# Sparse attention of a two-block transformer: rounds of one head of each group, gates applied to the outcome, all merges behind the attention

## The diff under test

The compressed branch is computed for all eight heads of a query block at once (`few_...`). The selected and windowed branches go in 32 rounds; a round is one head of each group, whose queries and keys lie on the two halves of the partitions. One VectorE instruction adds the distances to the scores and takes their maximum; the slope is moved out of it, into the scale of the queries (divided by it) and the scale of the exponential. The probabilities are turned and applied as they come; the two heads' outcomes go to the two halves of a PSUM bank's partitions. The reciprocal times the gate is spread over the bank by small matmuls and multiplied into the outcome, and the branches are added in SBUF. All 24 merges follow the attention. Cut to its core (the old units' functions, which are removed, stand above):

```diff
     nsa_hi = tiles(place("nsa_hi", 4 * TX, F32R, at=at_a(5)), TX)
     nsa_lo = tiles(place("nsa_lo", 4 * TX, F32R, at=at_a(7)), TX)
-    nsa_rows = [mod_row[:, 0:4 * 32], place("scores_selected", 2048, at=at_x(2)),
-                place("scores_windowed", 2048, at=at_a(8))]
+    nsa_sum = tiles(place("nsa_sum", 4 * TX, at=at_a(7)), TX)
+    nsa_rows = [place(f"nsa_scores{i}", TX, at=(at_x(2) if i < 4 else at_a(8) - 4 * 2048) + 2048 * i) for i in range(8)]
+    few_at = late_at + 2048
+    few_turned = [place("few_turned", TX, at=few_at), sq_sum[:, 0:TX]]
...
-    for m in range(KD):
-        merges += [(m, n) for n in range(3) if n or m >= TOTALS]
+        for branch in (1, 2):
+            u = Unit()
+            u.n, u.blk, u.branch, u.L = len(sparse_units), blk, branch, (blk + 1) * BLK
+            u.small = [nsa_smalls[u.n % 2][:, 8 * i:8 * i + 8] for i in range(4)]
+            sparse_units.append(u)
+            sparse_rounds += [(u, i) for i in range(4)]
+    ROUNDS = len(sparse_rounds)
+
...
+
+    def few_small(blk):
+
+        return (ssm_small[:, 24 * (blk % 2) + 8 * i:24 * (blk % 2) + 8 * i + 8] for i in range(3))
+
+    def few_row(blk):
+        return mod_row[:, 256 * (blk % 2):256 * (blk % 2) + 8 * NCMP].rearrange("p (h n) -> p h n", n=NCMP)
+
+    def round_row(r, side):
+        return nsa_rows[2 * (r % 4) + side][:, 0:sparse_rounds[r][0].L]
+
+    def round_slot(r, side):
+        return scratch[2 * (r % 2) + side][:, 0:sparse_rounds[r][0].L]
+
+
+    merges = [(m, n) for m in range(KD) for n in range(3)]
     merge_no = {mn: i for i, mn in enumerate(merges)}
     BRANCH = ("br_ssm", "br_sb", "br_nsa")
...
+        def sparse_scores(r):
+            u, i = sparse_rounds[r]
+            dsts = [take(("nsa_s", r, side), at=2 * (r % 2) + side) for side in range(2)]
+            for side in range(2):
+                on = slice(side * HD, (side + 1) * HD)
+                ins = T.matmul(dsts[side][:, 0:u.L], nq[on, i, u.blk * BLK:(u.blk + 1) * BLK],
+                               nk[on, u.branch - 1, 0:u.L], start=True, stop=True)
+            ins.then_inc(*scored.tick(("nsa", r)))
+
+        def sparse_turn(r):
+            u, i = sparse_rounds[r]
+            for side in range(2):
+                dst = take(("nsa_pt", r, side), at=4 + side)
+                pe.wait_ge(*exped["nsa", r, side])
+                for b in range(u.blk + 1):
+                    cols = slice(b * BLK, (b + 1) * BLK)
+                    ins = T.transpose(dst[:, cols], round_row(r, side)[:, cols], ident)
+                ins.then_inc(*turned.tick(("nsa", r, side)))
+
+        def sparse_apply(r):
+            u, i = sparse_rounds[r]
+            if i == 0:
+                take(("nsa_o", u.n), at=6)
+            pe.wait_ge(*evacuated["nsa_pt", r])
+            pe.wait_ge(*copied["nsa_pt", r])
+            for b in range(u.blk + 1):
+                for side in range(2):
+                    v0 = (u.branch - 1) * P + side * HD
+                    o = psum[side * HD:(side + 1) * HD, 6 * 512 + i * BLK:6 * 512 + (i + 1) * BLK]
+                    ins = T.matmul(o, nv[:, b, v0:v0 + HD], round_slot(r, side)[:, b * BLK:(b + 1) * BLK],
+                                   start=b == 0, stop=b == u.blk, skip_group_check=True)
+            ins.then_inc(*applied.tick(("nsa", r)))
+
+        def sparse_factors(u):
+
+            rec = u.small[3]
+            dst = take(("nsa_f", u.n), at=4)
+            pe.wait_ge(*softened["nsa_rec", u.n])
+            for i in range(4):
+                for side in range(2):
+                    ins = T.matmul(dst[side * HD:(side + 1) * HD, i * P:(i + 1) * P],
+                                   rec[:, 2 * i + side:2 * i + side + 1].broadcast_to([P, HD]), ident,
+                                   start=True, stop=True)
+            ins.then_inc(*spread.tick(("nsa", u.n)))
+
+        def few_scores(blk, side):
+            if side == 0:
+                take(("few", blk), at=7)
+            else:
+                pe.wait_ge(*scored["few", blk, 0])
+            on = slice(side * HD, (side + 1) * HD)
+            for i in range(4):
+                h = 4 * side + i
+                ins = T.matmul(ps(("few", blk))[:, h * NCMP:(h + 1) * NCMP], nq[on, i, blk * BLK:(blk + 1) * BLK],
+                               kc[on, 0:NCMP], start=True, stop=True)
+            ins.then_inc(*scored.tick(("few", blk, side)))
+
+        def few_turn(blk):
+            for side in range(2):
+                dst = take(("few_pt", blk, side), at=4 + side)
+                pe.wait_ge(*softened["few", blk])
+                for i in range(4):
+                    ins = T.transpose(dst[0:NCMP, i * P:(i + 1) * P], few_row(blk)[:, 4 * side + i, :], ident)
+                ins.then_inc(*turned.tick(("few", blk, side)))
+
+        def few_apply(blk):
+            dst = take(("few_o", blk), at=7)
+            pe.wait_ge(*evacuated["few_pt", blk])
+            pe.wait_ge(*copied["few_pt", blk])
+            for side in range(2):
+                ins = T.matmul(dst[side * HD:(side + 1) * HD, :], vc[0:NCMP, side * HD:(side + 1) * HD],
+                               few_turned[side][0:NCMP, :], start=True, stop=True)
+            ins.then_inc(*applied.tick(("few", blk)))
+
+        for step in range(ROUNDS + 3):
+            if step < ROUNDS:
+                sparse_scores(step)
+            if step in FEW_AT:
+                few_scores(FEW_AT[step], 0)
+            if 0 <= step - 2 < ROUNDS:
+                sparse_turn(step - 2)
+            if step - 1 in FEW_AT:
+                few_scores(FEW_AT[step - 1], 1)
+            if step - 3 >= 0:
+                u, i = sparse_rounds[step - 3]
+                if i == 3:
+                    sparse_factors(u)
+                sparse_apply(step - 3)
+            if step - 3 in FEW_AT:
+                few_turn(FEW_AT[step - 3])
...
                 act.wait_ge(*product_done["nq", m])
                 act.wait_ge(*scanned["state", NBLK - 2, 1])
-                S.activation(nq[:, m, :], ps(("nq", m)), ACT.Copy, scale=HD ** -0.5
+                S.activation(nq[:, m, :], ps(("nq", m)), ACT.Identity, scale=param("nq_scale", m)
...
+        def sparse_copy(r):
+            act.wait_ge(*turned["nsa", r, 0])
+            if r >= 2:
+                act.wait_ge(*applied["nsa", r - 2])
+            u, _ = sparse_rounds[r]
+            S.copy(round_slot(r, 0), ps(("nsa_pt", r, 0))[:, 0:u.L]
+                   ).then_inc(*evacuated.tick(("nsa_pt", r), bank=("nsa_pt", r, 0)))
+
+        for step in range(ROUNDS + 3):
+            if 0 <= step - 2 < ROUNDS:
+                sparse_copy(step - 2)
+            if step < ROUNDS:
+                u, i = sparse_rounds[step]
+                _, neg, tot, _ = u.small
+                act.wait_ge(*softened["nsa_neg", step])
+                for side in range(2):
+                    c, row = 2 * i + side, round_row(step, side)
+                    S.activation(row, row, ACT.Exp, bias=neg[:, c:c + 1], scale=float(SLOPES[4 * side + i]),
+                                 accum_out=tot[:, c:c + 1]).then_inc(*exped.tick(("nsa", step, side)))
+            if step - 1 in FEW_AT:
+                blk = FEW_AT[step - 1]
+                act.wait_ge(*softened["few_below", blk])
+                S.activation(few_row(blk), few_row(blk), ACT.Exp).then_inc(*exped.tick(("few", blk)))
+            if step >= 3:
+                u, i = sparse_rounds[step - 3]
+                if i == 3:
+                    act.wait_ge(*spread["nsa", u.n])
+                    S.copy(scratch[4][:, 0:512], ps(("nsa_f", u.n))
+                           ).then_inc(*evacuated.tick(("nsa_f", u.n), bank=("nsa_f", u.n)))
+            if step - 3 in FEW_AT:
+                blk = FEW_AT[step - 3]
+                act.wait_ge(*turned["few", blk, 0])
+                S.copy(few_turned[0][0:NCMP, :], ps(("few_pt", blk, 0))[0:NCMP, :]
+                       ).then_inc(*evacuated.tick(("few_pt", blk), bank=("few_pt", blk, 0)))
+            if step - 4 in FEW_AT:
+                blk = FEW_AT[step - 4]
+                act.wait_ge(*applied["few", blk])
+                S.copy(nsa_sum[:, :, blk * BLK:(blk + 1) * BLK], ps(("few_o", blk)).rearrange("p (h q) -> p h q", q=P)
+                       ).then_inc(*evacuated.tick(("few_o", blk), bank=("few_o", blk)))
+            if step >= 3:
+                if i == 3 and u.branch == 2:
+                    act.wait_ge(*combined["nsa", u.n])
+                    at = slice(u.blk * BLK, (u.blk + 1) * BLK)
+                    S.copy(nsa_hi[:, :, at], nsa_sum[:, :, at]).then_inc(*hi_made.tick(("nsa", u.blk), *(
+                        ["nsa"] if u.blk == NBLK - 1 else [])))
         act.wait_ge(*lo_made["nsa"])
         for m in range(KD):
             for n in range(3):
...
+        def sparse_copy(r):
+            dve.wait_ge(*turned["nsa", r, 1])
+            if r >= 2:
+                dve.wait_ge(*applied["nsa", r - 2])
+            u, _ = sparse_rounds[r]
```

(223 more changed lines are left out.)

1 line of the change is left out of this document (removed).

## What the kernel has to compute

```python
def nsa_attention(q, kv, gate, ...):          # g = 2 groups of 4 query heads of 64, s = 512
    q = q.reshape(bsz, s, g, hg, dh)
    k_cmp, v_cmp, k_sel, v_sel, k_win, v_win = ...
    gate = jax.nn.sigmoid(gate).reshape(bsz, s, 3, g, hg)
    kc, vc = compress_blocks(k_cmp, ...), compress_blocks(v_cmp, ...)   # 31 compressed keys
    def block(q0):                              # 32 queries at a time
        dist_c = tpos[:, None] - cmp_end[None, :]
        sc = einsum('bqghd,bngd->bghqn', qb, kc) * scale - slopes * dist_c
        p_cmp = masked_softmax(sc, dist_c >= 0)
        o_cmp = einsum('bghqn,bngd->bqghd', p_cmp, vc)
        # up to 8 selected blocks of 64 keys (512 keys are 8 blocks, so all of them)
        ss = einsum('bqghd,bgqnkd->bghqnk', qb, ks) * scale - slopes * dist_s
        o_sel = einsum('bghqm,bgqmd->bqghd', masked_softmax(ss, dist_s >= 0), vs)
        # window of 512 keys
        sw = einsum('bqghd,bkgd->bghqk', qb, kwb) * scale - slopes * dist_w
        o_win = einsum('bghqk,bkgd->bqghd', masked_softmax(sw, wmask), vwb)
        return gb[:, :, 0] * o_cmp + gb[:, :, 1] * o_sel + gb[:, :, 2] * o_win
    ...
def second_block(x, ...):
    ...
    gm = sigmoid(merge_gate).reshape(bsz, s, 3, D_MODEL)
    mixed = gm[:, :, 0] * (y_ssm @ w_br_ssm) + gm[:, :, 1] * (y_sb @ w_br_sb) + gm[:, :, 2] * (y_nsa @ w_br_nsa)
    x = x + rms_norm(mixed @ w_out, post_mix_norm)
    ...
```

## Where the time went without the edit

| | before |
|---|---|
| median of 3 executions | 3040.83 us (3040.47 to 3049.36) |
| profiled execution, its own time | 3049.38 us |
| span of its profile | 3047.9 us |
| PE busy | 2766.6 us (91%) |
| DVE busy | 1171.8 us (38%) |
| ACT busy | 1016.9 us (33%) |
| POOL busy | 832.6 us (27%) |
| mean granted TensorE clock | 0.928 |
| chain that ended last | PE 83%, DVE 9%, ACT 4%, DMA 1%, issue 1% |

### Profiler output for the unedited kernel

How to read it: one execution, slowest core, us unless ns; L and a number is a source line. 1 busy time by engine, 2 the same in 40 slices (tenths; PEclk the granted TensorE clock), 3 DMA queues, 4 the chain that set the end, 5 groups by cost and what they waited for, 6 DMA issues and landing times.

```text
span 3047.9 us, 33582 instructions
## 1 busy us (share of the span) xinstructions
PE 2766.6 (91%) x13796; PEld 2209.1 (72%) x13796; DVE 1171.8 (38%) x2007; ACT 1016.9 (33%) x1585; POOL 832.6 (27%) x359
## 2 busy tenths in 40 slices
PE   3998899999999988999999799977789899799996
PEld 2776678888888865578888677866655588688885
DVE  3567343313223346443223325324445421341423
ACT  2111332213212326443333346422344332343422
POOL 0221132222222220044444332310110144244442
PEclk6999899999999999999999899877779999899998
DMA  5333123323221210023232321111100022222221
GB/s 202 126 126 118 42 77 124 104 90 119 90 94 53 75 62 1 17 81 104 90 104 80 106 70 51 65 63 50 45 25 21 28 97 100 90 97 97 97 95 64
DMA packets 72281, 247.04 MB, mean 81 GB/s; under 512 B 8128, under 2 KB 8640, under 8 KB 72128
## 3 DMA queue, kind: packets, MB, share of 16 engines
q1 hardware_dynamic: 53424, 186.83, 17.9%
q10 hardware_dynamic: 18704, 58.05, 5.4%
HBM read 240.66 MB, written 4.19 MB: 80 GB/s over the span
## 4 chain that ended last, share of the span: by engine, by line
PE 83%; DVE 9%; ACT 4%; DMA 1%; issue 1%; POOL 0%; ACTq 0%; DVEq 0%
PE psum L566 21%; PE psum L567 20%; PE psum L568 20%; PE psum L697 2%; PE psum L645 1%; DVE conv L1908 1%; PE psum L780 1%; PE psum L596 1%; PE psum L598 1%; PE psum L597 1%; PE psum L800 1%; DVE scratch L1787 1%; PE psum L1055 1%; PE psum L790 1%; PE psum L609 1%
## 5 line engine op out<-in xcount | busy, mean ns | idle before, releaser
L2406 POOL TENSOR_TENSOR w_lo<-w_raw,w_hi 128x1024 fp32r<-128x1024 f32 (+2 forms) x355 | 832.4, 2349 | 2182.6 <-ACT w_hi L1106 2182.5
L566 PE MATMUL psum<-h_hi,w_hi 128*128 128x512 f32 (+1 forms) x2128 | 799.0, 375 | 3.4 <-DVE psum L1921 3.4
L567 PE MATMUL psum<-h_lo,w_hi 128*128 128x512 f32 (+1 forms) x2128 | 786.2, 369 | 0.0
L568 PE MATMUL psum<-h_hi,w_lo 128*128 128x512 f32 (+1 forms) x2128 | 785.3, 369 | 0.0
L1787 DVE SCALAR_TENSOR_TENSOR scratch<-psum,params,scratch 128x511 f32<-128x511 f32 (+3 forms) x416 | 277.3, 686 | 573.7 <-ACT scratch L1177 529.4
L1106 ACT CAST w_hi<-w_raw 128x1024 fp32r<-128x1024 f32 (+2 forms) x355 | 358.3, 1010 | 370.1 <-PE psum L568 226.4
L566 PEld LDWEIGHTS psum<-h_hi,w_hi 128*128 128x128 f32 x2128 | 407.1, 191 | 92.8 <-issue 19.0
L567 PEld LDWEIGHTS psum<-h_lo,w_hi 128*128 128x128 f32 x2128 | 407.2, 191 | 67.3 <-issue 1.9
L568 PEld LDWEIGHTS psum<-h_hi,w_lo 128*128 128x128 f32 x2128 | 406.4, 191 | 68.0
L566 PE MATMUL psum<-g_hi,w_hi 128*128 128x512 f32 (+1 forms) x704 | 257.9, 366 | 7.2 <-DVE g_lo L1811 7.2
L567 PE MATMUL psum<-g_lo,w_hi 128*128 128x512 f32 (+1 forms) x704 | 257.3, 366 | 0.0
(11 more groups left out here) (342 smaller groups left out, 3293.3 us busy)
## 6 DMA issues: line engine op xcount, KB each, us to landing
w_raw<-in_up SPq DMA_DIRECT2D x132, 512.0 KB, 3.6
mod_ring<-in_mod ACTq DMA_DIRECT2D x80, 512.0 KB, 4.3
w_raw<-in_down SPq DMA_DIRECT2D x48, 512.0 KB, 3.7
w_raw<-in_gate SPq DMA_DIRECT2D x24, 512.0 KB, 3.6
w_raw<-in_in_ab SPq DMA_DIRECT2D x20, 512.0 KB, 3.7
w_raw<-in_down_end SPq DMA_DIRECT2D x24, 384.0 KB, 3.0
mod_first<-in_mod SPq DMA_DIRECT2D x16, 512.0 KB, 18.3
w_raw<-in_xbc SPq DMA_DIRECT2D x16, 512.0 KB, 3.6
```

Source lines behind the costliest of these rows:

```text
L566: T.matmul(to, hi[:, k, :], a_hi, start=k == 0, stop=False)
L567: T.matmul(to, hi[:, k, :], a_lo, start=False, stop=False)
L568: ins = T.matmul(to, lo[:, k, :], a_hi, start=False, stop=k == kt - 1)
L2406: G.tensor_tensor(w_lo[q][:, 0:size], raw[i % NRAW][:, 0:size], f32(w_hi[q][:, 0:size]), ALU.subtract).then_inc(*weight_lo.tick(i))
```

## Forecast, written ahead of the run

TensorE was taken to lead the sparse attention's chain. Terms of 71, 23, 10, 15 and 5 us give 124; with 54 and 4, 182 us replace 232, 50 less: 2990 us, between 2966 and 3014 in 8 cases of 10.

## Timing with the edit

The kernel now needs 1.1% less time.

| | before | after |
|---|---|---|
| median | 3043.66 us (3040.47 to 3049.36, 4 executions) | 3008.82 us (3005.79 to 3016.23, 4 executions) |
| ratio | | 0.9887, 95% interval 0.9862 to 0.9913 |
| profiled execution | 3049.38 us, span 3047.9 us | 3005.79 us, span 3004.3 us |

The account below looks back on a forecast made before the run.

Parts of the forecast that it names:

- The new rounds behave like the first block's window attention, 124 us.: Sparse attention: new rounds, built like the first block's window attention, take 124 us in all, without the ten products.
- The price of 0.44 us per head and key block: Window attention's unit of eight heads and five key blocks, 17.6 us; 160 such pieces in sparse attention make about 71 us.
- the compressed branch: Sparse attention: estimated 23 us, four times two batches of scores at 1.9 us and some 2 us of turning and applying.
- shorter units: Sparse attention: estimated 10 us for more and shorter units.
- the clock: Sparse attention, first two query blocks: estimated 15 us for a low clock, as little work keeps TensorE busy.
- filling: Sparse attention: estimated 5 us of filling and draining.
- Heads on opposite halves overlap.: Window attention scores: two heads over 640 keys take 1.28 to 1.35 us; old sparse attention, over 512 keys, 1.91 us.
- Ten products cost 54 us behind, and 4 us of waiting for split weights.: Behind sparse attention: ten gate and branch products at 5.4 us each, plus a first split-weight wait no product now covers.
- A low clock in the first two query blocks, 15 us.: Start of sparse attention: little work keeps TensorE busy, so a low clock adds 15 us; 0.50 was granted before.
- 182 us replace 232: 50 us less.: Sparse attention and the products behind it: 124 us of rounds, 54 of products, 4 of waiting, against 232 us before.
- The slower side (about 3048 us, by a low clock and a chain through VectorE and ScalarE).: Sparse attention: clock near 0.50 throughout, rounds double to about 180 us, 58 us behind them; slower had chance 0.04.

## Looking back

### Why the prediction was right, and where it was short

The time lay in the forecast range and on the forecast side; the gain was 35 us instead of 50, because a loss outside the stage was not seen. The main cause of the measured outcome is the new sparse attention, the rounds of two heads with their shorter softmax: with the products moved behind in both kernels, the old units took 3064.11 us and the rounds 2987.24 us, 77 us less (the rounds with 108 more unused parameter columns, which shift every tile by 512 bytes and give the large products the pace that they had before the change). Two losses stand against it. Moving the products alone, in the old kernel, cost 18 us by the medians (ratio 1.0049, by which it is 15). Adding 20 unused parameter columns alone, as many as the change adds, cost 25 us (ratio 1.0078, by which it is 24). 77 - 18 - 25 is 34 us; 34.8 were measured.

**"The new rounds behave like the first block's window attention, 124 us."** Right, and a little cautious: 114.8 us. The price of 0.44 us per head and key block, taken from a stage of the same kernel with the same structure, carried: a round of two heads over four key blocks takes 3.1 us in the chain, 0.39 us per head and block before a unit's end is counted. The terms added to it (the compressed branch, shorter units, the clock, filling) were not measured one by one.

**"Heads on opposite halves overlap."** Shown for the scores. With the second head's scores held until the first's were done, and the heads applied one after the other, the scores' busy time went from 30.5 to 60.2 us, the stage from 114.5 to 147.6 us and the kernel from 2987.24 to 3015.2 us. The Trainium skill says the same of small matmuls (TensorE: Matmul & The Clock Gate, The mechanism: tiles at different row groups run concurrently); the trace agrees, with 1.06 us for two heads over 512 keys where the old form took 1.91. The hold costs a little more than the overlap alone: two heads then take 2.23 us. The rest of the 77 us was not taken apart by a run. The traces show two things that go with it: TensorE stands still for 28 of 194 us in the old units without the products and for 10 of 115 us in the rounds, and its granted clock is 0.72 there and 0.87 here. VectorE's work, 112.8 us there and 76.2 us here, is shorter: the maximum now comes with the distances, and the division falls on the outcome.

**"Ten products cost 54 us behind, and 4 us of waiting for split weights."** The 54 us were right at the old pace: the 960 matmuls of all merges take 217.5 us in the changed kernel with its tiles shifted by 512 bytes, so 240 take 54.4 us. The wait did not come: the first product follows the last applied matmul within 0.01 us.

**"A low clock in the first two query blocks, 15 us."** The place was right: 0.59 and 0.84 in the first two stretches of 30 us, then 1.00. The size was not measured by itself.

**"182 us replace 232: 50 us less."** This is where it was short. The local exchange was larger than forecast, some 55 us from the start of the stage to the end of the merges even at the slower pace: the stage came out 9 us shorter than the sum had it, and the 4 us of waiting did not come. But the sum took the rest of the kernel as unchanged, and it was not: saturated matmuls began 233 ns apart instead of 226 in every stage, also in stages that run before the change. The 20 columns stand ahead of all other tiles, and with each tile's place rounded up to 32 bytes they moved the split weights by 96 bytes and the activations by 128. A gap of 32 bytes directly ahead of the split weights, in a kernel that had the columns and nothing else of the change, brought back 226 ns and the old time (ratio 0.9996, 0.9983 to 1.0010). It shifts the split weights by 128 bytes, as far as the activations; whether their own place or their distance from the activations decides stays open. That the total still fell inside the range, near its slow end, is in part luck: 13 us on the good side of the sum stood against some 24 that it did not have.

**The slower side (about 3048 us, by a low clock and a chain through VectorE and ScalarE).** It did not come: from 2250 us on the clock stayed at 1.00. What did pull that way was not on the list.

### What to carry to other kernels

Two heads of 64 on opposite halves of TensorE give scores at little more than half the price (1.06 against 1.91 us), and an existing stage of the same shape is the best price list for it. Products put into waits cost less than their own time, but only while those waits last: ten products made the old stage 39 us longer (232 against 193 us) and cost 54 us behind it. Rework the waits first, then move the fillers. Whether a few products would still pay inside the new rounds, where TensorE stands still for some 10 us, was not run. When a change adds even a few columns ahead of other tiles, compare the count of matmuls in a saturated stretch that was not changed; here a pad that shifted all tiles by 512 bytes was worth 22 us on top of the change's 35.

### What the runs showed of the hardware

- The places of the tiles in SBUF set the pace of 512-column matmuls at the full clock: 226 ns in the kernel before, 233 ns with the split weights moved by 96 bytes and the activations by 128, and 226 ns again with both moved by 128 or both by 512. The weight loads take 187 to 188 ns in all of these. On this kernel the slower pace costs 0.8%. Only these shifts and the next one were run, so neither a rule on the weights' own boundary nor one on their distance from the activations is shown. The Trainium skill (SBUF — State Buffer, Operand start alignment) asks only that an operand start at a multiple of its element size, and calls this a matter of legality and not of speed; here the speed differs between places that are all allowed.
- Activations moved by 64 bytes alone gave 229 ns in the first block's feed-forward and 233 ns in the second's, and a time that cannot be told from the old one (1.0015, 0.9994 to 1.0036). Why is open.
- Matmuls on opposite halves of the rows overlap: two heads' scores over 512 keys take 1.06 us, against 1.91 on one half, one after the other, and 2.23 when the second waits for the first. For the halves of the columns, with 128-column matmuls, interleaving the two heads instead of applying one after the other was worth only 7 us of busy time (25.9 against 32.7 us); there neighbours on the same half were not held apart, so how much of them overlaps anyway is not shown.
